# A causal convolution over 31 tokens in 16 phases instead of 4, and its layer block in another order

## The edit

The convolution's partitions become 8 channels x 16 token phases. 128 channels take 16 groups of 3 matmuls with 56 or 48 columns, in place of 4 groups of 9 with 224 or 192. Of the weights only the taps are loaded, and VectorE expands them for each `q` by eight multiplications with the columns of an 8-channel selector (`exp`). The bounces through memory have runs of 56 or 48 elements in three of four cases; the read of the result is contiguous. The GLU product is written in the new phase order by twice the instructions, and the SiLU of the tail puts the phases back. The bias is added with the mean's subtraction.

The output products of the previous block now come between the transposes, before the odd block. In the block come four `d` channel blocks, v, four `d` with convolutions, all `g`, then `c`, with the tail's steps (now eleven) from the third `c` on. The scaling by rstd (`ssq`) stands on VectorE in both kernels. `concat` chunks are consumed in another order in the output products.

The order of an odd block is shown without the lines that it replaces.

```diff
-NB = (NT + ZH) // 4
+NB = (NT + ZH) // 16
...
+    def tap(self, k, q):
+        self.need([("wsc", "taps", SEQ[k][0] // 2, q)])
+        self.add("tap", k, q)
...
     def odd(self, k):
+        if k == SEQ.index((1, 0)):
+            self.add("zpad", k)
+        self.add("exp", k, 0)
+        self.tap(k, 2)
+        self.add("exp", k, 1)
+        self.tap(k, 3)
+        for u in range(2):
+            j = self.next_unit()
+            for qq in range(2):
+                self.add("d", k, 2 * u + qq, j)
+                if u == 1:
+                    self.add("zR", k, qq)
+            self.load_unit(j + 3)
+            self.ticks(self.urgent, 4)
+        j0, j1 = self.next_unit(), self.next_unit()
+        l, s = SEQ[k]
+        for idx in range(len(in_subs(l, s))):
+            if in_subs(l, s)[idx][1] == 128:
+                self.add("v", k, idx, j0, j1)
+        self.add("vend", k, j0, j1)
+        self.load_unit(j0 + 3)
+        self.load_unit(j1 + 3)
+        self.ticks(self.urgent, 4)
+        for q in range(2):
             self.add("cv", k, q)
             self.add("czW", k, q)
+            self.add("zR", k, q + 2)
+            self.add("exp", k, q + 2)
+            self.tap(k, q + 4)
+        for u in range(2, 4):
+            j = self.next_unit()
+            for qq in range(2):
+                q = 2 * u + qq - 2
+                self.add("d", k, q + 2, j)
+                self.add("czR", k, q - 2)
+                if q > 2:
+                    self.add("zR", k, q + 1)
+                self.add("cv", k, q)
+                self.add("czW", k, q)
+                self.add("exp", k, q + 2)
+                if q + 4 < 8:
+                    self.tap(k, q + 4)
+            self.load_unit(j + 3)
+            self.ticks(self.urgent, 4)
+        self.add("zR", k, 7)
+        for u in range(2):
+            j = self.next_unit()
+            for c in range(4):
+                self.add("g", k, u, c, j)
+                if u == 0 and c % 2 == 1:
+                    q = 6 + c // 2
+                    self.add("czR", k, q - 2)
+                    self.add("sqr", k, c - 1)
+                    self.add("sqr", k, c)
+                    self.add("cv", k, q)
+                    self.add("czW", k, q)
+                if u == 1 and c % 2 == 1:
+                    self.add("czR", k, 6 + c // 2)
+                if u == 1 and c >= 2:
+                    self.add("sqr", k, c + 2)
+            self.load_unit(j + 3)
+            self.ticks(self.urgent, 4)
         self.preload(k)
+        for u in range(4):
+            j = self.next_unit()
+            for qq in range(2):
+                self.c(k, u, qq, j)
+                n = 2 * u + qq
+                if n == 0:
+                    self.add("sqr", k, 6)
+                    self.add("sqr", k, 7)
+                    self.add("stat", k)
+                    self.add("fin1", k)
+                    self.add("fin2", k)
+                elif n == 1:
+                    self.add("fin3", k)
+                else:
+                    self.add("step", k, 2 * n - 4)
+                    if n < 7:
+                        self.add("step", k, 2 * n - 3)
+        if k + 1 < NK and SEQ[k + 1][0] % 2 == 1:
+            self.tap(k + 1, 0)
+            self.tap(k + 1, 1)
...
-            if l % 2 == 1:
-                j0, j1 = self.next_unit(), self.next_unit()
-                for idx in range(4):
-                    self.t_one(k, idx)
-                if steps:
-                    self.add("oe", kp, 0)
-                    self.add("step", kp, steps.pop(0))
-                for idx in range(ni):
-                    if 4 <= idx + 2 < ni:
-                        self.t_one(k, idx + 2)
-                    if in_subs(l, s)[idx][1] == 128:
-                        self.add("v", k, idx, j0, j1)
-                    if steps:
-                        self.add("step", kp, steps.pop(0))
-                self.add("vend", k, j0, j1)
-                self.load_unit(j0 + 3)
-                self.load_unit(j1 + 3)
-                for c in steps:
-                    self.add("step", kp, c)
-                for idx in outs:
...
+        return list(range(6)) + list(range(8, 14)) + [6, 7, 14, 15]
...
-                Bc = Wo // 4
+                Bc = Wo // 16
                 pe.wait_ge(z_in[q % 2], z_in[q % 2].at("z", k, q))
                 if k == SEQ.index((1, 0)):
                     pe.wait_ge(po, po.at("zpad", k, q % 2))
-                base = wc_base(k)
+                pe.wait_ge(dv, dv.at("exp", k, q))
                 for gp in range(2):
                     b = take(ac, "cz", k, q, gp)
-                    for g2 in range(2):
-                        g = gp * 2 + g2
-                        n = base + q * 4 + g
-                        pe.wait_ge(bandw_in[n % 8], bandw_in[n % 8].at(n))
-                        for d in range(9):
-                            i = e.matmul(bank(b)[:, g2 * Bc:(g2 + 1) * Bc], lhsT=wc[n % 8][:, d, :], rhs=zp[q % 2][:, g, 8 - d:8 - d + Bc], start=d == 0, stop=d == 8)
+                    for g8 in range(8):
+                        g = gp * 8 + g8
+                        for d in range(3):
+                            i = e.matmul(bank(b)[:, g8 * Bc:(g8 + 1) * Bc], lhsT=wc[q % 2][:, g * 3 + d, :], rhs=zp[q % 2][:, g, 2 - d:2 - d + Bc], start=d == 0, stop=d == 2)
...
+                    e.activation(out=cz[q % 2][:, gp * 8:gp * 8 + 8, 0:Bc], in_=bank(banks["cz", k, q, gp])[:, 0:8 * Bc].rearrange("p (g b) -> p g b", g=8),
+                                 func=AF.Copy, scale=0.5).then_inc(ac.sem, ac.up("cz", k, q, gp))
...
-            elif what == "wcs":
-                _, i_, g = ev
-                dve.wait_ge(taps_in, taps_in.at(i_))
-                dve.wait_ge(c_cid, c_cid.at("cid"))
-                if g >= 2:
-                    dve.wait_ge(band_out[g % 2], band_out[g % 2].at("band", i_, g - 2))
-                e.tensor_tensor(out=wst[g % 2], in0=rep32.unsqueeze(1).to_broadcast([128, 36, 32]),
-                                in1=wcl[:, g * 36:(g + 1) * 36].unsqueeze(2).to_broadcast([128, 36, 32]), op=ALU.mult).then_inc(dv.sem, dv.up("band", i_, g))
+            elif what == "exp":
+                _, k, q = ev
+                dve.wait_ge(c_rep, c_rep.at("rep"))
+                dve.wait_ge(taps_in[q % 2], taps_in[q % 2].at("tap", k, q))
+                if q >= 2:
+                    dve.wait_ge(mm, mm.at("cv", k, q - 2))
+                for c in range(8):
+                    e.tensor_scalar(out=wc[q % 2][:, :, c * 16:(c + 1) * 16], in0=wtap[:, q % 2, :].rearrange("p (m f) -> p m f", f=16),
+                                    scalar1=rep8[:, c:c + 1], scalar2=None, op0=ALU.mult).then_inc(dv.sem, dv.up("exp", k, q))
...
+                    for f in range(nf):
+                        sl = slice(f * (n // nf), (f + 1) * (n // nf))
+                        o = zv[:, f, 0:h16, :] if part == 2 else zv[:, 2 * part + f, h16:Wz // 16, :]
+                        e.scalar_tensor_tensor(out=o, in0=th[t][:, sl].rearrange("p (b m) -> p b m", m=4), scalar=1.0,
+                                               in1=bank(banks["z", k, q, part])[:, sl].rearrange("p (b m) -> p b m", m=4), op0=ALU.add, op1=ALU.mult).then_inc(dv.sem, dv.up("z", k, q, part))
...
-                    a = dd[q % 2][:, 0:Wo]
                     dve.wait_ge(ac, ac.at("mean", k, 1))
-                    if q >= 2:
-                        dve.wait_ge(ac, ac.at("s1", k, q - 2))
-                    e.tensor_tensor(out=a, in0=concat[:, 8 + q, 0:Wo], in1=ssum[:, 0:Wo], op=ALU.subtract).then_inc(dv.sem, dv.up())
+                    if q >= 3:
+                        dve.wait_ge(ac, ac.at("s1", k, q - 3))
+                    e.scalar_tensor_tensor(out=dd[q % 3][:, 0:Wo], in0=concat[:, 8 + q, 0:Wo], scalar=dbc[:, q:q + 1], in1=ssum[:, 0:Wo], op0=ALU.add, op1=ALU.subtract).then_inc(dv.sem, dv.up("dc", k, q))
                     dve.wait_ge(dv, dv.n)
+                    a = dd[q % 3][:, 0:Wo]
                     e.tensor_tensor(out=a, in0=a, in1=ssq[:, 0:Wo], op=ALU.mult).then_inc(dv.sem, dv.up("dd", k, q))
...
+                e.dma_start(out=zd[q, :, :, b0:b0 + Wz // 16], in_=concat[:, 8 + q, 0:Wz].rearrange("p (f b) -> p f b", f=16)).then_inc(c.sem, c.up("z", k, q))
...
-                    e.dma_start(out=zp[q % 2][f * 32:(f + 1) * 32, :, p0:Bc + 8],
-                                in_=zd[q, :, f, b0 - 8 + p0:b0 + Bc].rearrange("(g c) b -> c g b", g=4)).then_inc(c.sem, c.up("z", k, q))
+                e.dma_start(out=zp[q % 2][:, :, p0:Bc + 2], in_=zd[q, :, :, b0 - 2 + p0:b0 + Bc].rearrange("(g c) f b -> (c f) g b", g=16)).then_inc(c.sem, c.up("z", k, q))
...
-                    e.dma_start(out=czd[q, :, f, 0:Wo // 4].rearrange("(g c) b -> c g b", g=4), in_=cz[q % 2][f * 32:(f + 1) * 32, :, 0:Wo // 4]).then_inc(c.sem, c.up(k, q))
```

(149 more changed lines are left out.)

231 lines of the change are left out of this document (80 added, 151 removed).

## What the kernel has to compute

```python
def sgu_conformer_layer(x, w_in, w_out, ...):
    u, v, gc, a, bglu, gd = split_cols(x @ w_in, [1024] * 6)
    # mixer C: spatial gating over 128-token blocks, 4 heads
    v = layer_norm(v, sgu_ln_g, sgu_ln_b)
    sv = einsum('hij,bnjhc->bnihc', ws, v) + sgu_b
    yc = u * sv * silu(gc)
    # mixer D: GLU -> causal depthwise conv(31) -> LayerNorm -> swish
    z = a * sigmoid(bglu)
    z = causal_depthwise_conv(z, dconv_w, dconv_b)   # 31 taps per channel
    z = silu(layer_norm(z, dnorm_g, dnorm_b))
    yd = z * silu(gd)
    return concatenate([yc, yd]) @ w_out
```

## The kernel as it stood

| | before |
|---|---|
| time, median of 3 runs (lowest to highest) | 4383.33 us (4364.52 to 4433.65) |
| profiled execution, span of its slowest core (of its fastest) | 4357.1 us (4330.3) |
| TensorE busy | 4088.0 us, 94% |
| VectorE busy | 2360.5 us, 54% |
| ScalarE busy | 1273.0 us, 29% |
| GpSimd busy | 1006.1 us, 23% |
| chain that ended last | TensorE 73%, DMA 8%, VectorE 8%, issue 4%, SyncE's queue 3% |
| DMA packets, those under 512 B | 420074, 184786 |

### Its profile

One profiled execution on the slowest core, in us unless ns is written; L12 is line 12 of the kernel. 1 busy time (PEld: TensorE's weight loads), 2 busy tenths in 40 slices (PEclk: granted clock), 3 DMA queues, 4 the chain that ended last, 5 costly groups with the idle time before them and its releaser, 6 DMA issues.

```text
span 4357.1 us, 68932 instructions; the slowest of 8 cores (4330.3 to 4357.1 us)
## 1 busy us (share of the span) xinstructions
PE 4088.0 (94%) x23352; PEld 2259.0 (52%) x23352; DVE 2360.5 (54%) x3684; ACT 1273.0 (29%) x2364; POOL 1006.1 (23%) x1350
## 2 busy tenths in 40 slices
PE   5899999999898999999989999999998999999997
PEld 2445555564544546464645455455555464646464
DVE  2466575876262542727266574757734537272625
ACT  1223232232232323323223232222323233232323
POOL 4231323113122040303032322212221404021212
PEclk9999999999999999999999999999999999999999
DMA  9857776555949576474749556444557554737472
GB/s 242 191 157 143 157 153 142 164 152 150 227 116 202 153 159 195 140 205 130 205 126 179 133 143 140 130 145 142 145 181 184 153 179 138 205 97 217 122 212 85
DMA packets 420074, 701.40 MB, mean 161 GB/s; under 512 B 184786, under 2 KB 273746, under 8 KB 389012
## 3 DMA queue, kind: packets, MB, share of 16 engines
q1 hardware_dynamic: 288276, 538.73, 40.6%
q0 software_dynamic: 131456, 158.26, 21.3%
HBM read 652.85 MB, written 171.64 MB: 189 GB/s over the span
## 4 chain that ended last, share of the span: by engine, by line
PE 73%; DMA 8%; DVE 8%; issue 4%; SPq 3%; ACT 2%; POOL 1%; DVEq 0%; ACTq 0%; POOLq 0%
PE ps L733 44%; PE ps L766 18%; PE ps L904 6%; DMA U<-wc_s 3%; PE ps L781 3%; SPq L1606 1%; DVE U L1346 1%; DVE U L1336 1%; DVE xT L1153 1%; DMA wu_s<-U 1%; DMA xb<-xin 1%; SPq L1615 1%; DMA zd<-concat 1%; DVE stt L1130 1%; DMA rbuf<-w_out 1%
## 5 line engine op out<-in xcount | busy, mean ns | idle before, releaser
L733 PE MATMUL ps<-xT,wbuf 128*128 128x384 bf16 (+5 forms) x14208 | 2533.4, 340 | 86.5 <-DVE U L1182 52.7
L733 PEld LDWEIGHTS ps<-xT,wbuf 128*128 128x128 bf16 x14208 | 1381.4, 98 | 1190.4 <-issue 112.6
L766 PE MATMUL ps<-wout_bf,concat 128*128 128x512 bf16 (+1 forms) x4192 | 920.4, 381 | 28.9 <-DVE concat L1353 18.0
L766 PEld LDWEIGHTS ps<-wout_bf,concat 128*128 128x128 bf16 (+1 forms) x4192 | 410.8, 98 | 532.7 <-issue 47.1
L953 ACT ACTIVATE rbuf<-rbuf,mvt 128x1024 f32<-128x1024 f32 (+1 forms) x131 | 150.4, 1148 | 818.3 <-DVE rbuf L1173 632.5
L1388 POOL DMA_DIRECT2D xb<-xs_a x260 | 139.3, 544 | 1005.9 <-DVE xT L1153 943.9
L1452 POOL TENSOR_TENSOR rbuf<-rbuf,lnb 128x1024 f32<-128x1024 f32 (+1 forms) x131 | 307.8, 2350 | 256.8 <-ACT rbuf L953 237.5
L1292 DVE SCALAR_TENSOR_TENSOR concat<-U,ps 128x384 bf16<-128x384 bf16 (+1 forms) x168 | 94.5, 568 | 492.0 <-PE ps L733 454.4
L1311 DVE SCALAR_TENSOR_TENSOR U<-ps,colp,Bias 128x224 f32<-128x224 f32 (+1 forms) x320 | 116.8, 427 | 438.3 <-PE ps L884 438.3
L904 PE MATMUL ps<-U 128*128 128x224 bf16 (+1 forms) x2880 | 289.4, 264 | 68.1 <-DMA U<-wc_s 63.2
L904 PEld LDWEIGHTS ps<-U 128*128 128x128 bf16 x2880 | 269.8, 102 | 91.2 <-issue 82.0
(11 more groups left out here) (84 smaller groups left out, 2826.2 us busy)
## 6 DMA issues: line engine op xcount, KB each, us to landing
wbuf<-wu_s SPq DMA_DIRECT2D x232, 1024.0 KB, 6.8
U<-wc_s SPq DMA_DIRECT2D x320, 288.0 KB, 6.4
xs_a<-rbuf POOLq DMA_DIRECT2D x65, 512.0 KB, 3.0
wu_s<-w_o POOLq DMA_DIRECT2D x96, 256.0 KB, 12.0
rbuf<-xs_a SPq DMA_DIRECT2D x40, 512.0 KB, 7.1
wc_s<-U SPq DMA_DIRECT2D x64, 288.0 KB, 4.5
rbuf<-xin SPq DMA_DIRECT2D x33, 512.0 KB, 3.8
xb<-xs_a POOLq DMA_DIRECT2D x260, 64.0 KB, 6.5
```

The costliest lines, as they stand in the source:

```text
L733: i = e.matmul(bank(b)[:, 0:n], lhsT=wbuf[:, slot, kc, c0:c0 + 128], rhs=a, start=kc == 0, stop=kc == 7)
L766: i = e.matmul(bank(b)[0:n, 0:512], lhsT=concat[:, kq, c0:c0 + n], rhs=wout[:, kq, h * 512:(h + 1) * 512], start=kq == first, stop=kq == last)
```

## Expected

TensorE, busy for 94% of the span, was taken to bound the kernel. From 4383 us, about 215 us of convolution work and waits go and 75 us of new waits come back: about 4240 us, range 4120 to 4420 us.

## Measured

Change in run time: +8.9%.

The changed kernel takes 4758.05 us (median of 4 runs, 4750.42 to 4776.98), 1.0894 times the kernel before, with a 95% interval of 1.0857 to 1.0931: slower by 9%. Some executions on these chips are slowed throughout by a lower clock on one die; they are left out of every ratio and comparison here, and for the experiments the undisturbed runs are given one by one.

The account below looks back on a forecast made before the run.

Parts of the forecast that it names:

- TensorE bounds the kernel: Whole kernel: TensorE busy for 94% of the span, 73% of the chain that ended last; its work and waits count.
- The convolution falls from 289 to about 190 us: Odd blocks' convolution on TensorE: 3,840 matmuls at an estimated 50 ns replace 2,880 at about 100 ns, 100 us less.
- The waits for band weights (63 us) and for transposes (52 us) go: TensorE in odd blocks: 63 us go with weights expanded on chip, 52 us before v products mostly go by reordering.
- The bounces have four times the runs: Convolution's bounces through memory: 112-byte runs, 2,048 in place of 512 for the write, which took 6.8 us before.
- I allow 75 us for the waits of bounces and tail: Odd blocks: 75 us come back as waits for the convolution's bounces, the tail under c products and VectorE's weight expansion.
- The strongest way to the other side: Convolution's bounces: 80 hold TensorE about 5 us each, giving back 400 us, some 4570 us; slower by over 2%: 0.17.
- VectorE takes about 8 us a c product against 6.5 us of TensorE: Tail under the c products: normalising two channel blocks beside the gating gives VectorE near 8 us against TensorE's 6.5 us.

## Review

### Why the prediction was wrong

The prediction was 4240 us with a range of 4120 to 4420 us; the time is 4758 us, 9% slower than before.

**The main cause.** The 16-phase convolution sends 6,272 runs (contiguous pieces) per 128 channels through memory in place of 2,048, most of them of 96 to 116 bytes. While they are under way the 16 DMA engines show a busy share of 1.20 at 100 GB/s, and TensorE waits. With every one of these transfers made of whole rows (a kernel that leaves out the shuffle of tokens and channels), and bytes, order and waits kept, it took 4214.57 and 4230.59 us in place of 4758, below the kernel before. In the profiles, TensorE's waits for the convolution's read and for the v products' weights went from 440 + 121 us to 75 + 5 us.

**The price of a run.** The packets of SyncE's queue took 47.8% of 16 x 4760.3 us in the changed kernel and 32.3% of 16 x 4229.0 us in the one with whole rows (packets, MB, share of 16 engines):

```profile
q1 hardware_dynamic: 589812, 439.92, 47.8%
...
q1 hardware_dynamic: 129012, 439.92, 32.3%
```

That is 14,550 us less for 460,800 packets fewer, about 32 ns for each run saved. It is a mean under load: the median of the short packets in the changed kernel's trace is 13 ns. The mean is 37 ns for those of 112 and 116 bytes and 20 ns for those of 96 and 100 bytes, which are as many, and the convolutions fed by the first kind waited twice as long (296 against 144 us). So the number of runs alone does not set the price, and what holds up the slow ones, in the engines or in the memory behind them, no run here shows. In one convolution stretch the busy share is 1.20 at 100 GB/s; with whole rows a stretch of the same kind ran at 0.71 and 201 GB/s:

```profile
1359.00:1416.00 57.00, 51.42 (x587) 30.97 (x586) 33.92 (x68) 21.84 (x39) 10.09 (x18) 0.94 0.71 201
```

The Trainium skill, page "DMA: Bandwidth & Descriptors", section "Specifications", calls 512 bytes the smallest transfer for line rate. The trace agrees in so far as runs of some 112 bytes went at 100 GB/s against 201 GB/s for whole rows, and no run here shows the limit itself.

**Step by step.** Each step of the prediction is told in short and then judged.

- TensorE bounds the kernel, so what counts is its work and its waits: right. Of the 403 us between the two profiles, +492 are idle time and -88 work.
- The convolution falls from 289 to about 190 us at 50 ns a matmul: right in direction, too cautious: 142.5 us, 37 ns a matmul.
- The waits for band weights (63 us) and for transposes (52 us) go: they went. But in the place of the second stands a wait of 121 us for the v products' weights, whose load lies behind the short runs.
- The bounces have four times the runs; I allow 75 us for the waits of bounces and tail: this is the step that failed. It took one transfer's landing, 6.8 us, and asked whether a GLU block of TensorE work would cover it. It did not count what all runs together ask of the engines. At the 32 ns measured under this load, 6,272 runs take 6,272 x 32 / 16 = 12.5 us of all sixteen engines per 128 channels. TensorE's work beside them, where GLU blocks and convolutions alternate, is about 8.6 us, and the engines, already busy to 0.70 in such a stretch before, also carry weights and taps. The measured pace was 18.2 us. Landing times of 12 to 16 us belong to that load and not to one transfer: the read of whole rows, 128 runs, took 13.1 us among the short ones and 4.9 us when all were long.
- The strongest way to the other side: the runs set the landing and each bounce holds TensorE for about 5 us, 400 us in all, 4570 us: the right mechanism with too small a price. The waits came to 440 us for the convolution alone, 5.5 us for each of 80, and the load spilled over onto the weights.
- VectorE takes about 8 us a c product against 6.5 us of TensorE: this showed as 33 us of waits for gating sums and 25 us for the gate's SiLU, much as allowed. Without the short runs the time came out near the forecast, 4214 to 4231 us against 4240 us, but partly by luck: the convolution's matmuls fell by 170 us (to 119.8 us) and not by 100, and the waits of bounce and tail were 135 us (75.5, 32.5 and 26.7) and not 75.

**Rivals.** The new order is not the cause: the kernel before, in its old order, with two writes of 2,048 short runs more per 128 channels that nothing waits for, took 5049.55 us instead of about 4354, and TensorE then waited 554 us for band weights. The same bytes in runs of 600 bytes cost some 230 us instead of 700, so about two thirds of that comes from cutting the bytes into more and shorter runs. The latency of the convolution's own write and read alone is not it either: lengthening only the write of its result, behind it, cut its waits from 440 to 233 us and the time to 4511.78 and 4516.77 us. A single queue in order looks like a smaller part: with that write moved to ScalarE's queue, short as it was, the kernel took 4665.49 and 4707.88 us. That run also held up ScalarE's own work, so the queue's share is not settled. And with the scaling by rstd on GpSimd it took 4654.36 and 4672.18 us, the convolution's wait at 373 us on a core where the changed kernel had 364 us. The ratios (1.0707 against 1.0894) differ by some 2%, but they come from two chips, so what the place of the scaling is worth stays open; the main loss is elsewhere.

**The clock.** In the convolution's stretch the mean granted clock fell to 0.75 (between its two levels, 2.4 and 1.2 GHz), after TensorE had stood idle for up to 17.6 us at a time; before, a stretch of that kind, without such gaps, had 1.00. It comes with the waits and adds to them: 32 matmuls that took 6.21 us then took 6.7 to 7.6 us. TensorE's busy time is about 70 us larger than with whole rows, part of which is records missing from that trace.

### What to carry to other kernels

When a change makes the runs of a transfer shorter, count the runs of the whole stretch, price each by a DMA engine's time measured under such a load, and set the sum over 16 engines against the compute that must hide it; the landing time of one transfer before the change says little, and so does the time of one unhindered run: at the median of 13 ns the short runs here come to 5 us per 128 channels, which 8.6 us of TensorE's work would cover. Bytes per second do not warn: here the bytes fell by 14% and the DMA became the bound. Look also at who shares the queue and the engines, since weight loads that were early enough before became waits of TensorE.

### What the hardware showed that was not expected

Small matmuls were cheaper than thought: 3,840 of 56 or 48 columns, each with its own 128 x 128 weights, took 142.5 us, 37 ns each, in the changed kernel.

VectorE's product got slower when its 2-byte output was spread. The GLU product with its output spread over the phases took, in the groups of the changed kernel,

```profile
L1263 DVE SCALAR_TENSOR_TENSOR concat<-U,ps 128x224 bf16<-128x224 bf16 x160 | 167.2, 1324 | 31.5 <-PE ps L704 31.5
```

against, for twice the elements in long rows, in the kernel before,

```profile
L1292 DVE SCALAR_TENSOR_TENSOR concat<-U,ps 128x448 bf16<-128x448 bf16 x80 | 49.1, 620 | 267.9 <-PE ps L733 257.4 <-ACT U L1042 10.5
```

1324 ns for 224 elements against 620 ns for 448: over four times as long per element by the mean. With 554 ns for 384 elements in long rows, 224 would take some 390 ns by my estimate, so the spread output took over three times that. ScalarE's SiLU that puts the phases back went the same way, 1963 ns against 1130 ns for 896 elements. Each makes up 1% of the chain that ended last in the changed kernel.

A transfer that nothing waits for is not free: the 160 extra writes of short runs cost the kernel before about 700 us. And an issue on SyncE, 0.4 us for the read `U<-zd` at its shortest, took up to 19.4 us in the changed kernel, and what SyncE issued next went out that much later. With whole rows the longest for this read was 1.8 us.
